# Spreading background row work over a transformer layer by other weights

### What is the reference?

```python
def chunk(hc):                      # peer_ffn, 128 tokens at a time
    ...
    ue = peer_u[experts]
    ve = peer_v[experts]
    act = jax.nn.gelu(jnp.einsum('td,thkd->thk', hc, ue).astype(jnp.float32), approximate=False)
    return jnp.einsum('thk,thkd->td', (g * act).astype(ve.dtype), ve)

def hybrid_layer(x, w_in, w_out, ln_g, ln_b, rel_bias, topk):
    proj = jnp.einsum('bsd,dn->bsn', x, w_in)
    qA, kA, vA, gA, qB, kB, vB, gB, qI, kI, wI = jnp.split(proj, SPLIT_POINTS, axis=-1)
    ...
    oA = stick_breaking_attention(heads(qA, HEADS_A), heads(kA, HEADS_A), heads(vA, HEADS_A))
    oB = dsa_sparse_attention(heads(qB, HEADS_B), heads(kB, HEADS_B), heads(vB, HEADS_B),
                              qI.reshape(b, s_len, IDX_HEADS, IDX_DIM), kI, wI,
                              rel_bias, topk)
    mix = jnp.concatenate([oA * jax.nn.silu(gA), oB * jax.nn.silu(gB)], axis=-1)
    y = jnp.einsum('bsm,md->bsd', mix, w_out)
    return layer_norm(ALPHA * x + y, ln_g, ln_b)
```

### What does the change do?

The weights of the points in `layer_points` are replaced. With `NT` tiles in a stage a point's weight is the number given; the rows that fall to a point are the differences of the running sum, scaled to 133 steps (128 rows and a lag of 5) and rounded down. The sum over both layers is 1032 before and 1092 after for the stage with two tiles, 576 and 732 for the stage with one. The first point of the first layer has weight 40 in both. Nothing else differs.

```diff
--- before.py
+++ after.py
@@ -1942,18 +1942,18 @@
 
 
     NT = len(tiles)
-    points = [(("first",), 16), (("start",), 14), (("kI",), 10 * NT), (("qI", 0), 11 * NT), (("qI", 1), 11 * NT)]
-    points += [(("v0", t), 19) for t in tiles]
-    points += [(("scores", t, h), 1) for t in tiles for h in range(1, HEADS, 2) if t >= 1]
-    points += [(("pair0",), 6 * NT), (("soft0",), 4)] + [(("g0", t), 19) for t in tiles]
+    points = [(("first",), 8), (("start",), 6), (("kI",), 4 * NT), (("qI", 0), 7 * NT), (("qI", 1), 7 * NT)]
+    points += [(("v0", t), 14) for t in tiles]
+    points += [(("scores", t, h), 3) for t in tiles for h in range(1, HEADS, 2) if t >= 1]
+    points += [(("pair0",), 7 * NT), (("soft0",), 4)] + [(("g0", t), 14) for t in tiles]
     for p in range(PAIRS):
-        points += [(("stick", p, n), 2 * NT) for n in range(4)]
+        points += [(("stick", p, n), 4 + 2 * NT) for n in range(4)]
         if p + 1 == PAIRS:
-            points[-2:-2] = [(("v1", t), 19) for t in tiles]
-    points += [(("keep",), 4)] + [(("g1", t), 19) for t in tiles] + [(("gate1",), 10 * NT)]
+            points[-2:-2] = [(("v1", t), 14) for t in tiles]
+    points += [(("keep",), 4)] + [(("g1", t), 14) for t in tiles] + [(("gate1",), 10 + 7 * NT)]
     for p in range(PAIRS):
-        points += [(("sparse", p, n), 2 * NT) for n in range(4)]
-    return points + [(("out",), 40 * NT), (("norm",), 6)]
+        points += [(("sparse", p, n), 3 + 2 * NT) for n in range(4)]
+    return points + [(("out",), 28 * NT), (("norm",), 14)]
 
 
 class Background:
```

### Where does the old version spend its time?

One profiled execution on the slowest core, in us unless ns is written; L12 is line 12 of the kernel. 1 busy time (PEld: TensorE's weight loads), 2 busy tenths in 40 slices (PEclk: granted clock), 3 DMA queues, 4 the chain that ended last, 5 costly groups with the idle time before them and its releaser, 6 DMA issues. The chain is left out here.

```text
span 2909.2 us, 30949 instructions
## 1 busy us (share of the span) xinstructions
PE 2414.1 (83%) x9839; PEld 1608.1 (55%) x9839; DVE 1745.2 (60%) x3659; ACT 903.1 (31%) x1736; POOL 1254.6 (43%) x947
## 2 busy tenths in 40 slices
PE   6997999968985988988888897799747565669897
PEld 4776878856763444433333575466435444446665
DVE  3444220013224998888895776977788798865151
ACT  3443222233322222222221344244334323323232
POOL 2321554433322234343436646665655776710000
PEclk9998999988997999999989898799778777869998
DMA  4321332232128899999999999999989999974643
GB/s 160 101 69 42 96 109 87 58 130 87 43 82 321 317 367 415 415 418 395 390 418 411 406 405 391 354 407 358 358 331 408 407 407 409 408 278 169 225 173 143
DMA packets 292060, 797.80 MB, mean 274 GB/s; under 512 B 22237, under 2 KB 143733, under 8 KB 259157
## 3 DMA queue, kind: packets, MB, share of 16 engines
q0 software_dynamic: 110592, 536.92, 46.3%
q1 hardware_dynamic: 181333, 259.25, 25.4%
HBM read 787.26 MB, written 14.07 MB: 275 GB/s over the span
## 5 line engine op out<-in xcount | busy, mean ns | idle before, releaser
L1355 POOL DMA_INDIRECT gathered<-in_peer_u,experts x256 | 321.7, 1257 | 217.2 <-DVE group_dots L2664 148.7
L1716 PE MATMUL peer_banks<-gathered,peer_diags 128*128 128x512 f32 x720 | 341.3, 630 | 50.9 <-ACT peer_diags L1771 50.8
L78 PE MATMUL group_banks<-group_x_t,group_ring 128*128 128x128 f32 (+1 forms) x2016 | 337.0, 330 | 20.4 <-ACT group_key_i L2504 8.1
L2680 DVE SCALAR_TENSOR_TENSOR x_res<-gathered,group_weights,x_res 128x1024 f32<-128x1024 f32 x256 | 330.5, 1291 | 10.4 <-DMA gathered<-in_peer_v,experts 5.1
L1353 POOL DMA_INDIRECT gathered<-in_peer_v,experts x256 | 288.6, 1127 | 109.7 <-issue 74.7
L78 PEld LDWEIGHTS group_banks<-group_x_t,group_ring 128*128 128x128 f32 x2016 | 304.0, 206 | 50.9 <-ACT group_x_t L2489 8.4
L2664 DVE CUSTOM_DVE_ANT_0 gathered<-gathered,late_nat 128x1024 f32<-128x1024 f32 x256 | 312.2, 1222 | 8.9 <-DMA gathered<-in_peer_u,experts 7.0
L1337 POOL DMA_INDIRECT gathered<-in_peer_rows,experts x180 | 195.8, 1088 | 271.0 <-PE peer_banks L1716 240.5
L1716 PEld LDWEIGHTS peer_banks<-gathered,peer_diags 128*128 128x128 f32 x720 | 143.6, 203 | 238.2 <-issue 238.2
L1811 DVE CUSTOM_DVE_ANT_0 peer_product<-gathered,early_nat 128x1024 f32<-128x1024 f32 x180 | 214.7, 1222 | 40.6 <-DMA gathered<-in_peer_rows,experts 40.5
L2299 PE MATMUL group_banks<-group_ring,group_x_t 128*128 128x512 f32 x512 | 227.5, 599 | 0.5 <-DMA group_ring<-in_weights 0.5
(11 more groups left out here) (381 smaller groups left out, 4395.8 us busy)
## 6 DMA issues: line engine op xcount, KB each, us to landing
group_ring<-in_weights SPq DMA_DIRECT2D x270, 512.0 KB, 8.3
mixer_wq<-in_w_in SPq DMA_DIRECT2D x24, 512.0 KB, 4.2
mixer_wk<-in_w_in SPq DMA_DIRECT2D x24, 512.0 KB, 5.5
peer_w<-in_w_pq SPq DMA_DIRECT2D x8, 1024.0 KB, 17.2
diff_wv<-in_w_in SPq DMA_DIRECT2D x8, 512.0 KB, 4.1
conv_wb<-in_w_in SPq DMA_DIRECT2D x8, 512.0 KB, 4.1
merge_w<-in_w_conv_out SPq DMA_DIRECT2D x8, 512.0 KB, 4.0
merge_w<-in_w_attn_out SPq DMA_DIRECT2D x8, 512.0 KB, 3.9
```

The costliest lines, as they stand in the source:

```text
L78: last = nc.tensor.matmul(out, lhsT, rhs, start=n == 0, stop=n == len(pairs) - 1)
L1355: nc.gpsimd.indirect_dma_start(m.gathered[:, slot, 0:D], None, A["peer_u"], bass.IndirectOffsetOnAxis(ap=at, axis=0)).then_inc(m.u_loaded[ ...
L1716: last = nc.tensor.matmul(ps[:, ACC[unit % 2] + half, :], diags[:, r % DIAGS, :], row_buffer(m, r)[:, D + half * BANK:D + (half + 1) * BAN ...
L2680: nc.vector.scalar_tensor_tensor(out=m.x[:, t, :], in0=row_buffer(m, r)[:, D:2 * D], scalar=weights[:, lot % bg.RING, n % bg.LOT:n % bg.LO ...
```

### What were the times without the change?

| what | value |
|---|---|
| median of 3 runs | 2911.49 us (2910.94 to 2913.32) |
| profiled execution | 2910.94 us, span 2909.2 us |
| TensorE busy | 2414.1 us (83%) |
| VectorE busy | 1745.2 us (60%) |
| ScalarE busy | 903.1 us (31%) |
| GpSimd busy | 1254.6 us (43%) |
| DMA moved | 797.80 MB, mean 274 GB/s |
| of it by the queue of the gathers (512 rows) | 536.92 MB, 1.05 MB a row |
| stage on tiles 0 and 1, in the trace | about 1616 to 2129 us |
| stage on tile 2 | about 2129 to 2597 us |
| stage on tile 3 | about 2597 us to the end |

### What happened to the run time?

New time over old: 1.0097, so slower.

The kernel after takes 2939.03 us (median of 4 runs, 2936.37 to 2945.23) against 2911.88 us before (4 runs): 27 us slower, ratio 1.0097 with a 95% interval of 1.0083 to 1.0110. The profiled execution has a span of 2933.8 us against 2909.2, 24.6 us more.

The account below looks back on a forecast made before the run. DMA bounds tile 2, so 0 there; on tiles 0 and 1, -10.9 us from filling the sparse heads' DMA dip and +6.6 beside the stick heads give -4.3, rounded with lighter projections to about -5: 2906 us, range 2886 to 2928.

Parts of the forecast that it names:

- The sparse heads would give back 10.9 us on tiles 0 and 1: Late sparse heads, tiles 0 and 1: two stretches of dipped DMA, filled up to 407 GB/s by moved rows, give back 10.9 us.
- Beside the stick heads the rows would overflow by 3.3 us a layer: Stick heads, tiles 0 and 1: VectorE busy 48.2 of 60 us, six more rows take 15.1; overflow 3.3 us, 6.6 in two layers.
- The rows taken from the output product would give nothing back on tiles 0 and 1: Output product: TensorE multiplies 30.09 us on end and VectorE already waits 7.68 us for it, so removing rows gains nothing.
- On tile 2 the DMA would set the time and the change would cost nothing: Stage on tile 2: DMA engines bound it at 406 and 407 GB/s, share 1.03, wherever rows stand; change 0.
- The same bytes: Tile 2: the claim that the same bytes take the same time wherever the rows stand, so the effect is 0.
- The lighter projections would give back under 1 us: Projections with fewer rows: a small gain, used in rounding the sum from -4.3 us to about -5.
- The forecast's own way to the slower side: Sparse heads: rows ahead of softplus and shift hold up TensorE, 12.6 us, output product's idle time unused; about 2926 us; slower 0.33.

### Why was the prediction wrong?

The forecast was 2906 us, 5 us faster, with a range up to 2928; measured were 2939 us, 27 us slower (ratio 1.0097, 1.0083 to 1.0110). **The cause**: the change moves peer rows, 2.5 us of VectorE each, out of the projections and the output product of the transformer layers, where TensorE has long runs of multiplications and VectorE has time or waits for it, into the stick-breaking and sparse heads, where VectorE's softplus, search, shift and gating steps take turns with those of ScalarE and TensorE. VectorE works through its program in order, so a row there can hold up such a step. With VectorE's work per row halved and all transfers kept, the new weights cost 5.0 us by the medians (2902.25 against 2897.27) and 8.5 by the ratios instead of 27, and on tiles 0 and 1 they cost 2.0 instead of 17.3. With about half of the row transfers left out and VectorE's work kept, they cost 57.7 (2908.12 against 2850.38), so the transfers that moved with the rows are not the cause. On tiles 0 and 1 TensorE lost most of it in the sparse heads, where it was idle for 29.4 and 28.4 us instead of 18.5 and 19.6.

In VectorE's timeline of the kernel after, four rows and a search now fill a whole softplus period beside the stick heads (two of the four softplus steps of the layer, L2742, with what lies between them):

```profile
1704.46 0.96 DVE L2742 SCALAR_TENSOR_TENSOR group_work<-group_banks,group_work 128x768 f32<-128x768 f32 x1 [3.37 <-ACT group_work L2542]
1705.34 1.22 DVE L2664 CUSTOM_DVE_ANT_0 gathered<-gathered,late_nat 128x1024 f32<-128x1024 f32 x1
...
1710.05 1.21 DVE L2664 CUSTOM_DVE_ANT_0 gathered<-gathered,late_nat 128x1024 f32<-128x1024 f32 x1
...
1712.39 0.41 DVE L2726 MAX8 group_best<-group_score 128x8 f32<-128x256 f32 x1
...
1716.67 1.23 DVE L2664 CUSTOM_DVE_ANT_0 gathered<-gathered,late_nat 128x1024 f32<-128x1024 f32 x1
...
1718.01 1.28 DVE L2680 SCALAR_TENSOR_TENSOR x_res<-gathered,group_weights,x_res 128x1024 f32<-128x1024 f32 x1
1719.21 0.95 DVE L2742 SCALAR_TENSOR_TENSOR group_work<-group_banks,group_work 128x768 f32<-128x768 f32 x1
```

From one softplus step to the next it is 14.75 us, all of it back to back. Before the change the two periods at this place held two rows each and took 10.22 and 13.62 us (1705.23 to 1715.45 to 1729.08), 4.2 us of them spent waiting for ScalarE. The second of the two L2742 rows has no wait ahead of it. What it needs of ScalarE was ready 2.9 us earlier, and the delay goes on from there:

```profile
1715.51 0.84 ACT L2542 ACTIVATE group_work<-group_work 128x768 f32<-128x768 f32 x1
...
1723.71 0.21 ACT L2477 ACTIVATE group_acts<-group_dots 128x4 f32<-128x4 f32 x1 [6.05 <-DVE group_dots L2664]
1725.51 0.38 ACT L2532 ACTIVATE group_k_t<-group_banks 128x256 f32<-128x256 f32 x1
1725.94 0.92 PE L2330 MATMUL group_banks<-group_q_t,group_k_t 64*128 64x256 f32 x8 [2.20 <-ACT group_k_t L2532]
```

ScalarE does one GELU for four rows. It waits 6.05 us here for the dot of the fourth, the copy of the keys stands behind that GELU in ScalarE's program, and TensorE waits 2.20 us for the copy. So a late row also reaches TensorE by way of ScalarE.

That the softplus step began at 1719.21, though its operand was there at 1716.35, agrees with the Trainium skill, PSUM — Partial Sum Buffer, section "Engine vs sequencer instructions": the queues of VectorE, ScalarE and GpSimd are strict FIFO.

Step by step:

1. *The sparse heads would give back 10.9 us on tiles 0 and 1, because the DMA dipped there (326 and 311 GB/s) while VectorE had time free.* This step failed worst: they grew by 7.7 and 4.5 us, together 12.1. The free time, 22.7 of 70.0 us in layer 0, was time in which VectorE waited ahead of a step: 18.1 us ahead of the shift, 11.06 of them for a bias that GpSimd could mask only when its load had landed, and 4.2 us for ScalarE. A row costs nothing only if it stands at such a point of the program and ends before the awaited operand comes. After the change VectorE still idles 19.1 us there, 9.5 of it in one wait for a GELU that ScalarE does in its own program order (such waits rose from 19.4 to 37.3 us in the stage). And the DMA's dip was not a resource that wanted filling (one of the two stretches, 1810 to 1835 us, also reaches past the sparse heads, which end at 1823.50, into the output product). GpSimd had issued no gather from 1793.6 to 1804.4 us, while it waited for the bias; that the dip comes from this gap is a reading of the timeline and was not tried by itself. What was tried: in the kernel with only four rows a layer moved from the output product to the sparse heads, the DMA rose there from 394 to 403 GB/s in layer 0, and these heads grew by 5.4 and 3.3 us all the same.
2. *Beside the stick heads the rows would overflow by 3.3 us a layer, 6.6 in two, as VectorE had 12 of 60 us free and six rows more take 15.1.* The direction was right and the size wrong by a factor of more than two: the stick heads grew by 6.4 and 10.4 us, 16.8 against 6.6. The sum assumed that VectorE could fill every free microsecond before the piece grew. VectorE's work rose from 62.4 to 74.6 us in a piece of 74.25, which would have cost 0.4; but 6 us of its waits remained, since steps wait for operands and rows can't all be done meanwhile.
3. *The rows taken from the output product would give nothing back on tiles 0 and 1.* Right: 32.1 to 32.1 and 31.9 to 30.9 us, while VectorE's wait for TensorE there rose from 7.68 to 15.25.
4. *On tile 2 the DMA would set the time and the change would cost nothing.* The bound was right up to the last output product, and with VectorE's row work halved the stage took 456.6 us instead of 457.1. The size was off by 5.0 us. That isn't VectorE's time, as 6.2 us remained with its row work halved. From the start of the stage to the end of its last sparse heads, before and then after (us, busy PE, PEld, DVE, ACT, POOL, clock, DMA share, GB/s):

```profile
2145.40:2567.95 422.55, 271.47 (x1428) 199.69 (x1428) 353.27 (x555) 153.11 (x242) 289.51 (x236) 0.78 1.03 408
```

```profile
2163.46:2589.77 426.31, 281.27 (x1428) 205.14 (x1428) 367.99 (x571) 158.84 (x247) 293.15 (x240) 0.78 1.03 408
```

At the same 408 GB/s this stretch takes 3.8 us more, so it moves 1.5 MB more; the other 1.2 us come behind it, where the DMA is no longer full. "The same bytes" was what failed. The windows of the passage from the residual addition on tiles 0 and 1 to the start on tile 2, before and then after, show one difference in the bytes:

```profile
2111.78:2145.40 33.62, 7.35 (x16) 2.24 (x14) 28.03 (x47) 6.02 (x10) 10.42 (x9) 0.61 0.65 243
```

```profile
2134.60:2163.46 28.86, 7.35 (x16) 2.24 (x14) 24.56 (x41) 6.01 (x10) 8.51 (x7) 0.61 0.52 187
```

That passage moved 33.62 x 243 = 8.2 MB before and 28.86 x 187 = 5.4 MB after. The missing 2.8 MB are 6.8 us at 408 GB/s, and at least part of them falls into the stage on tile 2, whose DMA has no time to spare. That the fewer rows at the first points cause it was not tried by itself. The crowded DMA also covered a loss of VectorE's: with about half of the gathers left out the same new weights cost 27.9 us on tile 2.
5. *The lighter projections would give back under 1 us.* Mis-sized on the other side: on tiles 0 and 1 the pieces ahead of the stick heads and the passage to the next stage gave back 10.7 us. The parts of that stage add up: 16.8 (stick heads) + 12.1 (sparse heads) - 0.9 (output product) - 10.7 = 17.3 us.

The forecast's own way to the slower side, rows holding up the softplus and shift steps, was the mechanism. The forecast gave 0.33 to a slower kernel. This way was priced with half of the sparse rows and the same 3.3 us beside the stick heads, which gave 2926; the stick heads alone cost 10 us more than that.

### What carries over to other kernels?

In these runs background work in an in-order engine's program was cheap where that engine waits for another engine's long run, and dear where its busy share was low but its steps alternate with others'. Free time in such a stretch can't be counted as room: on tiles 0 and 1, 11 to 12 us more VectorE work in pieces with 10 to 25 us free lengthened them by 4.5 to 10.4 us. Before moving such work, ask of each place what the engine's next own instruction is waiting for and who waits for its result.

A full DMA says that bytes set the pace, but it also hides what the engines would cost: with about half of the gathered bytes gone, the same reordering cost 57.7 us instead of 27.

### What did the runs show of the hardware?

A full DMA need not show as waits for the DMA. On tile 2 VectorE waited only 12.1 us in all for gathered rows before the change, and TensorE 4.6 us for weights at its projections, and yet leaving out about half of the gathered bytes gained 38.6 us of 457 there, while halving VectorE's row work gained 0.5. Part of the waiting stood under other names: VectorE waited 33.4 us ahead of the shifts, put down to "issue" (29.2) and to GpSimd (4.2), and only 8.2 us in the kernel with the old weights and about half of the gathers left out. On tiles 0 and 1 the same wait fell from 36.8 to 6.2 us, and GpSimd's wait for the bias to land from 20.0 to 7.6.

The sustained rate on tile 2 was 408 GB/s at a share of 1.03 over 422.55 us, by a program on one core. The Trainium skill, DMA: Bandwidth & Descriptors, section "Specifications", gives 435 GB/s as the fabric's ceiling and about 358 as the limit of a core's share of the memory; this trace lies between the two: one core's program went past the second figure, and for it the measured 408 counts.
